# Output stage of a hybrid decoder layer begun inside the recurrence, and two more raw weight slots for the query units

## What was changed

Four things are done.

1. The output stage is no longer a block of its own: its engine programs (`Tail`) are appended to those of the recurrence's block, with the same semaphore set, so the clearing and the barrier between them are gone. Tiles of the recurrence are moved so that the split slots, `Y` and the gate's matrix have memory of their own in time.
2. In the recurrence's last half, ScalarE rounds the attention output and units 0 to 4; in the last turn it rounds units 5 to 7. GpSimd does the subtractions of units 0 to 7. TensorE multiplies the gate between `outer_keys` and `transition`, unit 0 of the attention branch behind `transition`, and units 1 to 3 in pieces of two products behind each scan step. Units 16 to 20 are loaded ahead of units 14 and 15.
3. Scaling and shifting of the first three pairs' norms move between the last turn's scan steps. Branch units of the recurrence are taken with the last pair's part last.
4. The query units' stream has seven raw slots besides the two early ones, instead of five; units 5 to 8 are loaded earlier. Streams count `rounded` and `used` with one semaphore instead of one for each slot.

```diff
+                if i == 7:
+                    stream.load(sp, 5)
...
-            stream.load(sp, 5)
-            stream.load(sp, 6)
+            for u in (6, 7, 8):
+                stream.load(sp, u)
...
-            for u in range(7, OWN_UNITS):
+            for u in range(9, OWN_UNITS):
...
-        own = Stream(..., raw_slots(spare_raw) + raw_slots(raw) + [NSA[:, n:n + 2, 0:HALF] for n in (0, 2)],
+        own = Stream(..., raw_slots(spare_raw) + raw_slots(raw) + [NSA[:, 2:4, HALF:T], NSA[:, 0:2, 0:HALF],
+                                                             NSA[:, 2:4, 0:HALF], NSA[:, 0:2, HALF:T]],
...
@@ recurrence, SyncE
+            tail.load_gate(sp)
             for u, (kind, j) in enumerate(LAST_SLOTS[:LAST_AHEAD]):
...
+            tail.load_own(sp)
+            for u in range(last.n_raw, last.n_raw + PREPARED):      # PREPARED = 5
+                last.load(sp, u)
+            tail.sync(sp)                                           # waits for the last scan step
@@ recurrence, ScalarE, it == NORM_AT (= ITS - 1)
+                    tail.attention_hi(act)         # after turned(it, 4)
+                    last.round(act, 0)             # after turned(it, 8)
+                    last.round(act, 1)             # after turned(it, 16)
+                    last.round(act, 2)             # after turned(it, 32)
                     act.activation(ROOT, VAR, ACT.Sqrt, scale=1.0 / HD, bias=cst(A, "gneps")).then_inc(sem("norm"), 1)
+                    last.round(act, 3)
+                    last.round(act, 4)
+            own_wait("y0", ITS - 1)
+            for u in range(PREPARED, 8):
+                last.round(act, u)
+            tail.scalar(act)
@@ recurrence, VectorE
                 if it == ITS:
-                    dve.tensor_copy(GATE_IN, RJ[:, 13, OWN_COLS])
                     readers(pv)
                     for n in range(STEPS):
                         scan(it, n)
+                        if n == 0:
+                            wait("norm", INVERSE)
+                        if n < DONE:               # DONE = 3
+                            dve.scalar_tensor_tensor(NORM[:, n], NORM[:, n], par(A, LNW + n), ROOT[:, n], ...)
+                        if 0 < n <= DONE:
+                            dve.scalar_tensor_tensor(NORM[:, n - 1], NORM[:, n - 1], par(A, LNB + n - 1), ...)
+                        if n == DONE + 1:
+                            tail.gate_some(dve)
                 if it == NORM_AT:
                     dve.reciprocal(ROOT, ROOT).then_inc(sem("norm"), 1)
-                    for j in range(DONE):
-                        dve.scalar_tensor_tensor(NORM[:, j], NORM[:, j], par(A, LNW + j), ROOT[:, j], ...)
-                    for j in range(DONE):
-                        dve.scalar_tensor_tensor(NORM[:, j], NORM[:, j], par(A, LNB + j), BONUSES[:, j], ...)
+            tail.vector(dve)
@@ recurrence, TensorE
                     outer_keys(pv)
+                    if it == ITS:
+                        tail.gate(pe)              # four 128x128 products
                     transition(pv)
+                    if it == ITS:
+                        tail.attention_branch(pe, 0, range(6))
...
                 if it == ITS:
                     for n in range(STEPS):
                         scan(it, n)
+                        tail.attention_branch(pe, 1 + n // 3, range(2 * (n % 3), 2 * (n % 3) + 2))
+                    tail.attention_branch(pe, 3, range(4, 6))
+            tail.tensor(pe)
@@ output stage, order of units
-    order = [("branch", n, x, k) for x in range(2) for n in range(2) for k in range(2)]
+    order = [("branch", n, 0, k) for n in range(2) for k in range(2)]
+    order += [("branch", n, 1, k) for k in range(2) for n in range(2)]
@@ output stage, GpSimd
+        for u in range(POOL_RESTS):                # POOL_RESTS = 8
+            stream.rest(pool, u)
@@ output stage, VectorE
-            for u in range(1, N_UNITS):
+        stream.rest(dve, POOL_RESTS) ...           # units 8 to 79
```

More of the change, by code:

```diff
@@ L11 @@
 from contextlib import ExitStack, contextmanager
+from dataclasses import dataclass
 F32 = mybir.dt.float32
@@ L651, in _ @@
                                       ALU.mult).then_inc(normed, 1)
+            s, turn = stream.slot(OWN_UNITS - 1)
+            dve.wait_ge(stream.split[s], turn + 1)
             dve.wait_ge(gain, 1)
@@ L686, in place @@
         self.W, self.n_split = W, len(W)
-        self.rounded, self.split, self.used = (
-            [self.sem(f"w{n}{s}") for s in range(self.n_split)] for n in ("rounded", "split", "used"))
+        self.rounded, self.used = self.sem("wrounded"), self.sem("wused")
+        self.split = [self.sem(f"wsplit{s}") for s in range(self.n_split)]
     def slot(self, u):
@@ L699, in wait_used @@
     def wait_used(self, eng, u):
-        s, turn = self.slot(u)
-        eng.wait_ge(self.used[s], turn + 1)
+        eng.wait_ge(self.used, u + 1)
     def load(self, sp, u):
@@ L714, in round, with products, compress_and_attend @@
         if turn > 0:
-            act.wait_ge(self.used[s], turn)
-        act.activation(self.W[s][:, 0], self.raw[raw], ACT.Copy).then_inc(self.rounded[s], 1)
+            act.wait_ge(self.used, u - self.n_split + 1)
+        act.activation(self.W[s][:, 0], self.raw[raw], ACT.Copy).then_inc(self.rounded, 1)
     def rest(self, dve, u):
         s, turn = self.slot(u)
-        dve.wait_ge(self.rounded[s], turn + 1)
+        dve.wait_ge(self.rounded, u + 1)
         dve.tensor_tensor(self.W[s][:, 1], self.raw[self.raw_slot(u)[0]], self.W[s][:, 0].bitcast(F32),
                           ALU.subtract).then_inc(self.split[s], 1)
-    def products(self, pe, u, out, x, chunk, cols, first, last):
+    def products(self, pe, u, out, x, chunk, cols, first, last, pieces=range(6)):
         s, turn = self.slot(u)
[L727 to L736, removed]
+        if 0 in pieces:
+            pe.wait_ge(self.split[s], turn + 1)
+        for piece in pieces:
+            c, term = divmod(piece, 3)
+            tokens, weights = (lo_of(x) if term == 1 else hi_of(x)), (1 if term == 2 else 0)
+            done = pe.matmul(out, tokens[:, chunk + c, cols], self.W[s][:, weights, c, :], start=first and piece == 0,
+                             stop=last and piece == 5)
+        if 5 in pieces:
+            done.then_inc(self.used, 1)
+def compress_and_attend(nc, sem, A, WK, PS, NSA, KS, KW, KCMP, VT, VC, MASKS, BESIDES, masks_in, KV, W1, w1_loaded, filled, W2, SUM_BY, GATES,
                         SPREADB, spread_by, LORA, lora_in, R, R_PARTS, OUT, RJ, LOW):
@@ L1130, with rwkv_chunks @@
 LAST_AHEAD = 14
-def rwkv_chunks(nc, A, NV, WK, PS, RJ, LOW, LORA, SPREAD, R_PARTS, GATE_IN, last):
+def rwkv_chunks(nc, A, NV, WK, PS, RJ, LOW, LORA, SPREAD, R_PARTS, GATE_IN, outputs_after):
     DEC, AA, KN = (WK.at(4096 * x, PAIRS, 1024) for x in range(3))
@@ L1257, in rwkv_chunks @@
         sem = ctx.enter_context(cleared_semaphores(nc, "r_"))
+        last, tail = outputs_after(lambda n: sem("out_" + n), lambda eng: eng.wait_ge(sem("state"), scan_count(ITS + 1)))
         block = ctx.enter_context(nc.Block())
@@ L1334, in _ @@
                     turned(it, 4)
+                if it == NORM_AT:
+                    wait("dg", it)
+                    own_wait("p_own", it)
+                    own_wait("bonus", it)
+                    tail.attention_hi(act)
                 if it == 0:
@@ L1635, in _ @@
                         scan(it, n)
+                        if n == 0:
+                            wait("norm", INVERSE)
+                        if n < DONE:
+                            dve.scalar_tensor_tensor(NORM[:, n], NORM[:, n], par(A, LNW + n), ROOT[:, n], ALU.mult,
+                                                     ALU.mult).then_inc(sem("norm"), 1)
+                        if 0 < n <= DONE:
+                            wait("norm", SCALED + n - 1)
+                            dve.scalar_tensor_tensor(NORM[:, n - 1], NORM[:, n - 1], par(A, LNB + n - 1), BONUSES[:, n - 1], ALU.add,
+                                                     ALU.add).then_inc(sem("norm_out"), 1)
+                        if n == DONE + 1:
+                            wait("norm_out", DONE - 1)
+                            tail.gate_some(dve)
                 if it == NORM_AT:
@@ L1860, in _ @@
                     outer_keys(pv)
+                    if it == ITS:
+                        wait("gate_out", 0)
+                        tail.gate(pe)
                     transition(pv)
+                    if it == ITS:
+                        tail.attention_branch(pe, 0, range(6))
                 if it == 1:
@@ L1966, in last_order, with outputs @@
     return order
-def outputs(nc, A, PS, stream, x_own, out, stored, Y, first, GUP, g_in, split, GATE_IN):
+@dataclass
+class Tail:
+    load_gate: object
+    load_own: object
+    sync: object
+    attention_hi: object
+    scalar: object
+    pool: object
+    gate_some: object
+    vector: object
```

(143 more changed lines are left out.)

337 lines of the change are left out of this document (117 added, 220 removed).

## What the kernel has to compute

```
u    = rms_norm(x);  proj = u @ w_in
y_a  = nsa_attention(...)                      # 8 heads: compressed, selected and window branches
y_b  = rwkv7_time_mix(...)                     # 8 heads: state = state*w + sa*kk*a + v*k, over 1024 tokens,
                                               # then per head (y-mean)*rsqrt(var+eps)*ln_w+ln_b, + bonus, * g
x    = x + (sigmoid(g_a) * (y_a @ w_attn_branch) + sigmoid(g_b) * (y_b @ w_rwkv_branch)) @ w_out
h    = rms_norm(x)
x    = x + square(relu(h @ w_ffn_up)) @ w_ffn_down       # 1024 -> 4096 -> 1024
```

## The kernel as it stood

| what | before |
|---|---|
| time, median of three | 674.24 us |
| the profiled execution: its own time | 674.38 us |
| its span on the slowest core | 672.6 us |
| spans of the eight cores | 660.9 to 672.6 us |
| granted TensorE clock, mean, by core | 0.953 to 0.969 |
| PE busy | 585.7 us (87%) |
| PEld busy | 466.8 us (69%) |
| DVE busy | 435.3 us (65%) |
| ACT busy | 301.2 us (45%) |
| POOL busy | 105.4 us (16%) |

### Profiler output for the unedited kernel

The page is one execution under the profiler, slowest core; times in us unless marked ns, Lnnn a source line. Parts: engine busy times, 40 slices in busy tenths (PEclk is TensorE's granted clock), DMA queues, the critical chain, the costliest instruction groups (busy, mean ns, idle before and its releaser), DMA issues. The chain is left out here.

```text
span 672.6 us, 16224 instructions; the slowest of 8 cores (660.9 to 672.6 us)
## 1 busy us (share of the span) xinstructions
PE 585.7 (87%) x7050; PEld 466.8 (69%) x7050; DVE 435.3 (65%) x655; ACT 301.2 (45%) x454; POOL 105.4 (16%) x105
## 2 busy tenths in 40 slices
PE   5999999999996897997598788887878488999996
PEld 3788788888994663674456777776766366778885
DVE  3972676844356525786766565666455497899994
ACT  5821201111146665774455334444223254878782
POOL 0000000000030000004856236534400000000000
PEclk9999999999999997999699799999899587999999
DMA  8532212421268510000003111110110199699960
GB/s 240 183 100 89 68 57 63 161 95 63 65 162 281 173 49 1 1 1 1 2 2 123 39 35 67 35 61 8 35 64 4 42 317 288 225 324 344 326 245 31
DMA packets 24134, 75.19 MB, mean 112 GB/s; under 512 B 2720, under 2 KB 4128, under 8 KB 23936
## 3 DMA queue, kind: packets, MB, share of 16 engines
q1 hardware_dynamic: 23920, 74.12, 33.9%
q10 hardware_dynamic: 144, 0.04, 0.0%
HBM read 72.57 MB, written 0.52 MB: 109 GB/s over the span
## 5 line engine op out<-in xcount | busy, mean ns | idle before, releaser
L439 PE MATMUL psum<-u_hi,split 128*128 128x512 f32 (+1 forms) x248 | 93.6, 377 | 8.5 <-DVE split L541 7.2
L721 DVE TENSOR_TENSOR last_split<-kept,last_split 128x1024 fp32r<-128x1024 f32 x80 | 93.3, 1220 | 4.3 <-ACT last_split L716 4.3
L440 PE MATMUL psum<-u_lo,split 128*128 128x512 f32 (+1 forms) x248 | 92.4, 373 | 0.0
L441 PE MATMUL psum<-u_hi,split 128*128 128x512 f32 (+1 forms) x248 | 92.2, 372 | 0.0
L1687 PE MATMUL psum<-attn_tiles 64*64 64x64 f32 x2560 | 62.1, 230 | 20.6 <-issue 7.8
L716 ACT ACTIVATE last_split<-kept 128x1024 fp32r<-128x1024 f32 x80 | 78.4, 1052 | 0.0
L1292 ACT ACTIVATE attn_tiles<-psum 128x512 f32<-128x512 f32 (+1 forms) x60 | 34.1, 576 | 92.3 <-PE psum L1693 82.8
L1687 PEld LDWEIGHTS psum<-attn_tiles 64*64 64x64 f32 x2560 | 51.2, 140 | 29.7 <-issue 12.0
L729 PE MATMUL psum<-last_split,own_split 128*128 128x512 f32 x144 | 58.7, 408 | 5.1 <-DVE own_split L2170 2.2
L355 ACT ACTIVATE split<-raw 128x1024 fp32r<-128x1024 f32 x16 | 16.9, 1060 | 102.8 <-PE psum L441 102.8
L439 PEld LDWEIGHTS psum<-u_hi,split 128*128 128x128 f32 x248 | 47.2, 190 | 18.5 <-DVE u_lo L546 10.0
(11 more groups left out here) (286 smaller groups left out, 1151.1 us busy)
## 6 DMA issues: line engine op xcount, KB each, us to landing
kept<-w_last SPq DMA_DIRECT2D x80, 512.0 KB, 6.3
raw<-w_first SPq DMA_DIRECT2D x16, 512.0 KB, 4.1
raw<-w_own SPq DMA_DIRECT2D x8, 512.0 KB, 6.0
tiles_rk<-x SPq DMA_DIRECT2D x7, 512.0 KB, 11.3
attn_tiles<-w_own SPq DMA_DIRECT2D x6, 512.0 KB, 5.9
raw_spare<-w_own SPq DMA_DIRECT2D x4, 512.0 KB, 6.2
work<-w SPq DMA_DIRECT2D x2, 1024.0 KB, 8.5
attn_tiles<-w_tok SPq DMA_DIRECT2D x1, 1120.0 KB, 8.5
```

What stands on the lines that cost most here:

```text
L439: pe.matmul(out, W[:, s, 0, c, :], hi_of(U)[:, c, cols], start=c == 0, stop=False)
L440: pe.matmul(out, W[:, s, 0, c, :], lo_of(U)[:, c, cols], start=False, stop=False)
L441: last = pe.matmul(out, W[:, s, 1, c, :], hi_of(U)[:, c, cols], start=False, stop=c == KC - 1)
L721: dve.tensor_tensor(self.W[s][:, 1], self.raw[self.raw_slot(u)[0]], self.W[s][:, 0].bitcast(F32), ALU.subtract).then_inc(self.split[s], 1)
```

## Measured

The edit saved 1.4% of the run time.

| what | before | after |
|---|---|---|
| time, median of three | 674.24 us | 664.1 us (661.41 to 665.54) |
| ratio, 95% interval | | 0.9856 [0.9818, 0.9894], about 9.7 us |
| the profiled execution: its own time | 674.38 us | 665.54 us |
| its span on the slowest core | 672.6 us | 663.7 us |
| spans of the eight cores | 660.9 to 672.6 us | 649.9 to 663.7 us |

The slowest core is another one in the two profiles (7 and 1), and cores of one execution differ by more than the change is worth. So every core's trace is cut at the same instructions, and the table gives the median over the eight cores of each stretch's length in us.

What follows compares the result with a forecast made beforehand. Where the output stage begins, one chain of latencies, not throughput, was taken to bound the kernel. Gains of 7 + 2 + 3 = 12 us took 674.2 to 662 us, 1.8% faster, range 654 to 670.

Steps and rivals of the forecast that it cites:

- The three terms of the sum: Gains of 7 us up to the first product of w_out, 2 us before 573 us and 3 us in the query units.
- Query units, forecast 3 us: Query units from 205 to 215 us: two units of 512 KB loaded earlier, 3.3 us of transfer at 315 GB/s, counted as 3.
- Junction, forecast 7 us: From the scan to w_out: first product of w_out at 548 to 549 us instead of 555.9, 7 us won.
- the scan ending 3.5 us later: End of the recurrence's last scan: about 535.8 us, 3.5 us later, because of work added to the last turn.
- 8 + 4.5 us: Behind the scan: last pair's norm and units 6 and 7 about 8 us, then merge, transpose and split about 4.5 us.
- 3 us, for the gate's products, unit 0 and two roundings: Last turn: gate's products and unit 0 ahead of the additions add about 2 us, two ScalarE roundings about 1 us.
- about 0.1 to 0.2 us each: Last turn's scan: products and norms between scan steps add about 0.1 to 0.2 us each.
- subtractions of over 2 us on GpSimd as a way to lose: Part of the strongest way to no gain: GpSimd's subtractions over 2 us each, units 5 to 7 hold TensorE; about 675 us.
- Moves half of the branch products into the last turn: Output stage: half of the branch products go into the recurrence's last turn, part of the 7 us won before w_out.
- w_out, forecast 2 us because VectorE is relieved: Between the first product of w_out and 573 us: relieved VectorE should win about 2 us more.
- Behind 573 us nothing is lost: Behind 573.3 us TensorE is nearly full, so time won up to there should stay won.

## Review

### Why the prediction was right, and where it missed

I forecast 662.0 us (654 to 670), 1.8% faster. Measured were 664.1 us, 1.4% faster, ratio 0.9856 [0.9818, 0.9894].

**What made it faster.** Two things of about equal weight. TensorE's waits for weights in the query units went: with two more raw slots and four units loaded earlier, their stretch fell from 35.9 to 30.9 us. With the old slots and loads put back alone it took 36.3 us, and a fixed product early in the recurrence came 4.7 us later. And the way from the last turn of the recurrence to the first product of w_out fell from 38.15 to 32.4 us, 5.75 us, since work of the output stage is done inside the recurrence. With the gate's load and products put back behind the scan, 3.45 of these went; with 18 of the branch products behind the scan as well, 4.8.

**The sum is partly luck.** The three terms of the sum, forecast as 7, 2 and 3 us, measured 5.75, 1.15 and 5.0, together 11.9: misses of both signs cancel. Some 2.5 us that the sum did not have were lost inside the recurrence, and the whole won 9.7.

**Query units, forecast 3 us.** The mechanism was right: DMA stays at 0.98 and 1.00 of its time from 205 to 215 us, and TensorE, which worked 5.7 of these 10 us on one core before and 6.8 on another, now works 9.1. The size was low: 5.0 us. I priced two units' transfer, but what went is TensorE's idle time in the whole stretch, from 5.9 to 1.4 us in the median core. The clock has little part in it: six of the eight cores had 1.00 throughout before the change too.

**Junction, forecast 7 us.** I had the first product of w_out come 7 us earlier, with the scan ending 3.5 us later. It came 5.75 us earlier, counted from the last turn, and the scan ended 5.45 us later. Of its three steps one was right: behind the scan I had 8 + 4.5 us, and it measured 13.1. Ahead of the scan I had 3 us, for the gate's products, unit 0 and two roundings; the last turn grew by 1.15, all of it the gate's, since it is back at 6.85 us with the gate's load and products put behind the scan. The step that failed is the price of products and norms between scan steps, "about 0.1 to 0.2 us each". It measured 0.54 us a step (11.2 less 6.9, over eight). Nor do the terms add up to the 3.5 us: 3 us and eight steps of 0.1 to 0.2 are 3.8 to 4.6. Nearly all of the 0.54 us is one collision and what follows from it. A GpSimd subtraction of 2.37 us starts just ahead of a VectorE scaling that reads two SBUF tensors, which then takes 2.27 us instead of 0.34, on every core. TensorE waits 1.33 us for it, its granted clock falls from 1.00 to 0.54, and the inserted products then take 1.22 us a pair instead of 0.73. With only that subtraction moved, the scan took 7.2 us at a clock of 1.00, and the whole way 29.8 us instead of 32.4. With the 18 products moved behind the scan as well, the scan took 5.9 us, so the products cost 0.16 us a step, as forecast. What I didn't see was that GpSimd's new work holds up VectorE. I had named subtractions of over 2 us on GpSimd as a way to lose, and they took 2.36 us, but I named them as late data for TensorE. The Trainium skill's SBUF — State Buffer, "Who interferes with whom", states that a VectorE instruction with two SBUF inputs and a GpSimd instruction that reads SBUF exclude each other. The trace agrees, with the 2.27 us instead of 0.34.

**"Moves half of the branch products into the last turn", counted as part of the 7 us.** For the 18 products between the scan steps this was worth 0.55 us in the kernel as changed, and 2.9 us once GpSimd's subtraction was out of the way. The block gave back most of what the overlap had won.

**w_out, forecast 2 us because VectorE is relieved.** It was 1.15 us (21.5 to 20.35 us from the first product of w_out to the low part of the normed rows), and the same in all six variants of the changed kernel. The reason was wrong: it is TensorE's clock. Before the change three cores had a granted clock of 1.00 in this stretch, and they took 20.2 us; the five others, at 0.87 to 0.93, took 21.45 to 22.9. After it seven cores have 1.00 and take 20.4 us. At the same clock nothing is won. Why more cores hold the full clock there is not shown.

**Behind 573 us nothing is lost**, forecast, and so it is: the products of `up` and `down` took 88.8 us before and after, and what follows them 5.1.

**What stays open.** From the end of the query units to the means of the three groups the changed kernel took 2.5 us more in the median core. Most of it has a place: in the half in which the last pair is worked on, from the third pair's `readers` copy, ahead of its scan, to the means, 27.4 us became 29.0, and 29.0 to 29.95 in all six variants, while the first three pairs kept their times within 0.25 us. There the change put the rounding of the attention output and of units 0 to 4 and GpSimd's first subtractions; which of these costs it is not shown. The barrier alone was not tried. All that was neither the gate nor the 18 products nets 0.95 us over the three stretches (38.15 less 37.2), the norms' new place and the block included.

### What to carry to other kernels

A chain of short steps has room on its engines, but not for every guest: look what else starts in the same stretch, and whether GpSimd reads SBUF while VectorE reads two SBUF tensors. Here one operation blocked for 2 us cost 2.6 us net, twice what all the inserted products cost the scan (1.3 us). Such products were worth 2.9 us while TensorE kept its full clock, and 0.55 us once a stall had let it fall. And when cores scatter by more than a change is worth, cut all their traces at the same instructions: lengths of short stretches repeated within a few tenths of a us where the whole time did not repeat within 10.

### What the hardware showed that I had not expected

- One GpSimd tensor_tensor (128x1024, two SBUF inputs, 2.36 us) makes a VectorE scalar_tensor_tensor with two SBUF inputs take 2.27 us instead of 0.34, whether it stands in the scan or, with the subtraction moved, in the last norm (2.25 instead of 0.35 us). Begun 0.24 us behind GpSimd's it takes 2.27 us, begun 0.04 us behind it 2.45: both end 0.14 us after GpSimd's. A VectorE tensor_tensor of 128x64 with one input in PSUM ran beside it at 0.23 us.
- A stall of 1.33 us of TensorE, at the end of 4.10 us in which it was busy for 2.84, was followed by 7.3 us at a clock of 0.54; without the stall (busy for 7.23 of 7.50 us) it stayed at 1.00. On two cores, one with the old query slots and loads put back and one with the gate's load and products put behind the scan, the clock held at 1.00 in spite of the blocked scaling. Their scans took 8.6 us, where the median cores of these kernels took 10.95 and 10.05.
- The stretch of w_out took 20.2 us on the cores with a granted clock of 1.00 and up to 22.9 us at 0.87, in one execution of one kernel.
- A 128x1024 subtraction with high part and raw data in SBUF takes 2.36 us on GpSimd and 1.22 us on VectorE.
